# Mixing blocks of a streaming encoder: the recurrence chain one to two units earlier, a third pair of weight buffers, and moved gate products and transposes

**Profile.** One profiled execution on the slowest core, in us unless ns is written; L12 is line 12 of the kernel. 1 busy time (PEld: TensorE's weight loads), 2 busy tenths in 40 slices (PEclk: granted clock), 3 DMA queues, 4 the chain that ended last, 5 costly groups with the idle time before them and its releaser, 6 DMA issues.

```text
span 2065.9 us, 34148 instructions
## 1 busy us (share of the span) xinstructions
PE 1958.5 (95%) x11697; PEld 1855.7 (90%) x11697; DVE 1569.2 (76%) x2251; ACT 1072.6 (52%) x2053; POOL 404.9 (20%) x370
## 2 busy tenths in 40 slices
PE   6789999999997899999999999999999899999997
PEld 6778788788786689999999899999999899999997
DVE  6757868678689798778887977777777877777776
ACT  5555454654644555555555545444445544444443
POOL 2526637546476100100000001000000100000000
PEclk9989999999999999999999999999999999999999
DMA  6767686686774697767877887657767765555553
GB/s 185 204 192 227 195 260 203 197 265 199 218 234 134 186 335 248 238 203 246 268 247 223 287 273 211 193 173 234 230 183 242 248 201 175 178 174 175 177 176 125
DMA packets 368591, 442.17 MB, mean 214 GB/s; under 512 B 24640, under 2 KB 298592, under 8 KB 368448
## 3 DMA queue, kind: packets, MB, share of 16 engines
q1 hardware_dynamic: 366560, 434.64, 68.2%
q0 software_dynamic: 1888, 5.67, 0.8%
HBM read 346.00 MB, written 94.32 MB: 213 GB/s over the span
## 4 chain that ended last, share of the span: by engine, by line
PE 69%; DVE 11%; issue 7%; POOL 6%; ACT 3%; DMA 2%; SPq 0%; POOLq 0%; DVEq 0%; ACTq 0%
PE results L2112 20%; PE tail L2112 15%; PE scores_a L2112 15%; PE aux L2112 9%; PE results L1893 8%; DVE w_lo L1397 2%; DVE xc L1456 1%; DVE hn_lo L1544 1%; POOL prob L949 1%; PE aux L2016 1%; ACT w_hi L987 1%; POOL xrow L920 1%; POOL xrow L922 1%; POOL xrow L918 1%; DMA hacc<-h_scratch 1%
## 5 line engine op out<-in xcount | busy, mean ns | idle before, releaser
L1069 ACT ACTIVATE w_hi<-w_raw 128x512 fp32r<-128x512 f32 (+1 forms) x424 | 299.3, 729 | 335.8 <-PE results L2112 161.7
L1554 DVE TENSOR_TENSOR w_lo<-w_raw,w_hi 128x512 fp32r<-128x512 f32 (+1 forms) x424 | 341.8, 825 | 24.7 <-ACT w_hi L1069 24.5
L1893 PE MATMUL results<-xg_hi,w_hi 128*128 128x448 f32 (+1 forms) x560 | 211.5, 378 | 28.5 <-DVE w_lo L1397 21.9
L1893 PE MATMUL results<-xg_hi,w_lo 128*128 128x448 f32 (+1 forms) x560 | 201.1, 359 | 0.0
L1893 PE MATMUL results<-xg_lo,w_hi 128*128 128x448 f32 (+1 forms) x560 | 201.0, 359 | 0.0
L987 ACT ACTIVATE w_hi<-raw 128x1024 fp32r<-128x1024 f32 x110 | 116.5, 1059 | 162.2 <-PE results L1893 159.9
L1397 DVE TENSOR_TENSOR w_lo<-raw,w_hi 128x1024 fp32r<-128x1024 f32 x110 | 158.1, 1437 | 50.9 <-ACT w_hi L987 50.9
L2112 PE MATMUL results<-hn_hi,w_hi 128*128 128x348 f32 x576 | 187.1, 325 | 7.1 <-ACT held L1304 1.9
L2112 PE MATMUL results<-hn_hi,w_lo 128*128 128x348 f32 x576 | 185.1, 321 | 0.0
L2112 PE MATMUL results<-hn_lo,w_hi 128*128 128x348 f32 x576 | 185.1, 321 | 0.0
L2112 PE MATMUL scores_a<-hn_hi,w_hi 128*128 128x348 f32 x480 | 155.2, 323 | 0.5 <-DVE hn_lo L1544 0.4
(11 more groups left out here) (292 smaller groups left out, 5589.5 us busy)
## 6 DMA issues: line engine op xcount, KB each, us to landing
w_raw<-s_raw SPq DMA_DIRECT2D x120, 512.0 KB, 4.0
w_raw<-in_w_up SPq DMA_DIRECT2D x144, 256.0 KB, 4.1
w_raw<-in_w_down SPq DMA_DIRECT2D x144, 256.0 KB, 3.6
w_lo<-s_scratch SPq DMA_DIRECT2D x72, 512.0 KB, 4.2
w_hi<-s_scratch SPq DMA_DIRECT2D x144, 256.0 KB, 3.5
raw<-in_w_in SPq DMA_DIRECT2D x70, 512.0 KB, 5.0
s_raw<-xrow SPq DMA_DIRECT2D x46, 512.0 KB, 5.5
s_scratch<-w_lo SPq DMA_DIRECT2D x36, 512.0 KB, 5.3
```

Of the source, the lines that this page charges most:

```text
L1069: nc.scalar.activation(ring(w2_hi, u, ks[0], len(ks)), raw_slots(u, ks[0], len(ks)), ACT.Copy)\
L1554: nc.vector.tensor_tensor(w2_lo[u.s][:, PHYS[ks[0]]:PHYS[ks[0]] + len(ks), :], raw_slots(u, ks[0], len(ks)), ring(w2_hi.bitcast(F32), u, k ...
L1893: last = nc.tensor.matmul(out, wt, x(kx), start=(start and i == 0 and part == 0), stop=(stop and i == len(ks) - 1 and part == 2))
```

**Starting point.**

- median of 3 runs: 2066.34 us (2063.78 to 2070.09)
- the profiled execution: its time, its span: 2067.69 us, 2065.9 us
- TensorE matmul, busy: 1958.5 us (95%)
- VectorE, busy: 1569.2 us (76%)
- ScalarE, busy: 1072.6 us (52%)
- GpSimd, busy: 404.9 us (20%)
- 267 to 411 us (about one middle block): matmul, VectorE, ScalarE, GpSimd busy: 136.06, 104.71, 79.53, 80.47 us
- 554 to 730 us (the last block): the same: 157.08, 141.50, 88.75, 84.54 us

**Task.**

```python
z = rmsnorm(x, norm_mix_g) @ w_in              # 1024 -> q 512 | k 128 | v 128 | u 512 | gate 512
attn_out = banded attention over chunks of 64 (q, k, v), with sinks
xc = conv_b + sum(conv_w[j] * upad[:, j:j + t] for j in range(4))
r = sigmoid(xc @ wa + ba);  i = sigmoid(xc @ wx + bx)        # block diagonal, 8 heads
log_a = -8 * r * softplus(-lam);  a = exp(log_a)
bt = sqrt(-expm1(2 * log_a)) * (i * xc)
h_t = a_t * h_{t-1} + bt_t                                    # scan over time
lru_out = gelu(gate) * h
h = x + concat(attn_out, lru_out) @ w_out
y = h + square(relu(rmsnorm(h) @ w_up)) @ w_down              # then a final rmsnorm
```

**Modification.** The exponentials, the Newton step, the drive, the scan, the mixing product and its low part move to earlier units of each engine's loop (`EXPS` to `LOWS`; before, they were 5 and 6 with the tanh at 6 and 7, 6 and 7, 8 and 9, 9 and 10, 10 and 11, and 12 and 13). A third pair of weight buffers lies in the attention part of the mixing operand's memory, and the splits of the input projection run three units ahead in place of two. The results of the input projection go to four PSUM banks in place of two. The gate products are issued in the middle of the following unit's products in place of after a unit. The transposes of the next block's first rows come before the last transposes of the attention's probabilities. One sum on GpSimd moves behind the second half of `ix`.

```diff
 SUM_MADE = {"first": {"start": (0, 1), "ix0": (2,), "ix1": (3, 4), "scan": (5, 6), 1: (7,)},
-            "mid": {"start": (-2, -1, 0, 1), "ix0": (2, 3, 4), "ix1": (5,), "scan": (6, 7, 8), 0: (9,), 2: (10,), 3: (11,),
+            "mid": {"start": (-2, -1, 0, 1), "ix0": (2, 3), "ix1": (4, 5), "scan": (6, 7, 8), 0: (9,), 2: (10,), 3: (11,),
                     5: (12,), 6: (13,)},
...
 SOONER = ("mid",)
+EXPS, NEWTON, DRIVE, SCAN, MIXED, LOWS = (2, 4), (4, 5), (6, 7), (8, 9), (9, 10), (11, 12)
 YLAST = (3, 4, 5, 0, 1, 2)
...
+def w_slot(n):
...
+    return n % 3 if n < Z1 else n % 2
...
+def split_after(n):
...
+    if n == 21:
+        return 23, 24
+    return () if n == 11 else (n + 3,) if n < 11 else (n + 2,)
...
+        beside_mix = ExitStack()
+        beside_mix.enter_context(nc.sbuf_tensor("under_phase1", [P, 8 * D + 2 * KT * B1 + 2 * D + 5 * LT * B1 + LT * (B1 + 3) + KT * B1], F32))
+        w_hi.append(beside_mix.enter_context(nc.sbuf_tensor("w_hi2", [P, D], F32R)))
+        beside_mix.enter_context(nc.sbuf_tensor("under_mix", [P, KT * B1 - D], F32))
+        w_lo.append(beside_mix.enter_context(nc.sbuf_tensor("w_lo2", [P, D], F32R)))
+        beside_mix.close()
...
                 act.wait_ge(raw_in[g % 2], 32 * (loads + g // 2 + 1))
-                nc.scalar.activation(like_unit1(w_hi[n % 2], n % U1), raw_unit1(n % U1), ACT.Copy).then_inc(w_hi_done, 1)
+                nc.scalar.activation(like_unit1(w_hi[w_slot(n % U1)], n % U1), raw_unit1(n % U1), ACT.Copy).then_inc(w_hi_done, 1)
...
-                act.wait_ge(ready, blk.before(USES) + use_after(n))
-                split1(blk, n + 2)
+                for v in split_after(n):
+                    act.wait_ge(ready, blk.before(USES) + use_after(n))
+                    split1(blk, v)
...
                                                  bias=vec[:, at + j:at + j + 1]).then_inc(sig_done, 1)
-                    if u - blk.lag in (5, 6):
-                        h = u - blk.lag - 5
+                    if u - blk.lag in EXPS:
+                        h = EXPS.index(u - blk.lag)
                         act.wait_ge(sig_done, blk.before(8) + 4 * h + 4)
...
                             chain.n += 1
-                    if u - blk.lag in (6, 7):
-                        h = u - blk.lag - 6
                         act.wait_ge(act_chain, chain.base + chain.n)
...
                         deviation2(0)
-                    if u - blk.lag == 8:
+                    if u - blk.lag == NEWTON[1] + 1:
                         for h in range(2):
...
                             nc.scalar.activation(pair(rt, n, h), pair(rt, n, h), ACT.Sqrt, scale=4.0).then_inc(sqrt_done, 1)
-                    if u - blk.lag == 9:
+                    if u - blk.lag == 8:
+                        act.wait_ge(freed, 2 + blk.before(USES) + 2 * LT)
                         nc.scalar.activation(flat(gT, n), flat(gT, n), ACT.Gelu_apprx_tanh).then_inc(gelu_done, 1)
...
                                 nc.scalar.activation(krow[:, 1, :], aux[:, 1, 3 * P:4 * P], ACT.Copy).then_inc(vwin_copied, 1)
-                    if u - blk.lag in (10, 11):
-                        h = u - blk.lag - 10
+                    if u - blk.lag in MIXED:
+                        h = MIXED.index(u - blk.lag)
                         act.wait_ge(mixed, blk.before(2) + h + 1)
...
                         step1(blk, Z1 + r // 2)
+                if nxt:
+                    act.wait_ge(freed, 2 + blk.before(USES) + Z1 + 8)
+                    copy_x(nxt, 0)
                 attn_high(blk, rounds - 1)
...
                 else:
-
-                    act.wait_ge(freed, 2 + blk.before(USES) + Z1 + 8)
-                    copy_x(nxt, 0)
                     square_row(nxt, 0)
...
             row_diagonal(first, range(3))
+            split1(first, 2)
             act.wait_ge(setup_done, 2)
...
                 m = n % U1
-                nc.vector.tensor_tensor(like_unit1(w_lo[n % 2], m), raw_unit1(m), like_unit1(w_hi[n % 2].bitcast(F32), m),
+                nc.vector.tensor_tensor(like_unit1(w_lo[w_slot(m)], m), raw_unit1(m), like_unit1(w_hi[w_slot(m)].bitcast(F32), m),
                                         ALU.subtract).then_inc(w_lo_done, 1)
...
             def next_split(blk, n):
-                split1(blk, n + 2)
+                for v in split_after(n):
+                    split1(blk, v)
...
                 dve.wait_ge(ready, uses + u + 1)
-                z = banks[u % 2]
+                z = banks[u % 4]
                 if u < LT:
...
                         link(nc.vector.tensor_copy(uT[:, :, 0:3], uT[:, :, end:end + 3]))
-                    if u - blk.lag in (6, 7):
-                        h = u - blk.lag - 6
+                    if u - blk.lag in NEWTON:
+                        h = NEWTON.index(u - blk.lag)
                         q0, t, m = (pair(x, n, h) for x in (av, rt, xc))
...
                         link(nc.vector.scalar_tensor_tensor(q0, m, 2.0, q0, ALU.subtract, ALU.mult))
-                    if u - blk.lag in (8, 9):
-                        h = u - blk.lag - 8
+                    if u - blk.lag in DRIVE:
+                        h = DRIVE.index(u - blk.lag)
                         dve.wait_ge(sqrt_done, blk.before(2) + h + 1)
...
                         link(nc.vector.tensor_scalar(pair(av, n, h), pair(av, n, h), -2.0, -1.0, ALU.mult, ALU.add))
-                    if u - blk.lag in (9, 10):
-                        h = u - blk.lag - 9
+                    if u - blk.lag in SCAN:
+                        h = SCAN.index(u - blk.lag)
                         dve.wait_ge(scan_in, blk.before(2) + h + 1)
...
                         link(ins)
-                    if u - blk.lag in (10, 11):
-                        h = u - blk.lag - 10
+                    if u - blk.lag in MIXED:
+                        h = MIXED.index(u - blk.lag)
                         dve.wait_ge(gelu_done, blk.before(1) + 1)
...
                             nc.vector.tensor_copy(state[:, 24:28], carry[:, :]).then_inc(state_set, 1)
-                    if u in (12, 13):
-                        h = u - 12
+                    if u - blk.lag in LOWS:
+                        h = LOWS.index(u - blk.lag)
                         dve.wait_ge(lru_hi, blk.before(2) + h + 1)
...
             row_inverse(first)
+            split1(first, 2)
             dve.wait_ge(const_in, 5 * 16)
...
+            def gates(blk, j):
...
+                n = blk.n
+                pe.wait_ge(conv_done, blk.before(4) + j + 1)
+                for g in range(2):
+                    if j:
+                        pe.wait_ge(sig_done, blk.before(8) + 2 * j - 1 + g)
+                    elif g == 0:
+                        pe.wait_ge(std_done, blk.before(1) + 1)
+                    elif blk.first:
+                        pe.wait_ge(cache_copied, 2)
+                    nc.tensor.matmul(aux[:, g, 0:n], gate_w[:, g, j, :], tiles(xc, n)[:, j, :], start=True, stop=True)\
+                      .then_inc(gates_ready, 1)
...
                     pe.wait_ge(w_lo_done, units + u + 1)
-                    pe.wait_ge(freed, uses + u + 1)
+                    if u < 2 or u >= 4:
+                        pe.wait_ge(freed, uses + (u + 1 if u < 2 else u - 1))
                     if u == 0:
...
                     else:
-                        last = product(banks[u % 2][:, 0:n], u % 2, (P, 0), lambda k: xg_hi[:, k, 0:n],
-                                       lambda k: xg_lo[:, k, 0:n], [(c, c) for c in range(KT)])
+                        for cs in (range(4), range(4, KT)):
+                            last = product(banks[u % 4][:, 0:n], w_slot(u), (P, 0), lambda k: xg_hi[:, k, 0:n],
+                                           lambda k: xg_lo[:, k, 0:n], [(c, c) for c in cs], start=cs[0] == 0, stop=cs[0] == 4)
+                            if cs[0] == 0 and 2 <= u - blk.lag < 6:
+                                gates(blk, u - blk.lag - 2)
                     last.then_inc(ready, 1)
...
                         pe.wait_ge(const_in, 5 * 16)
-                    if 1 <= u - blk.lag < 5:
-                        j = u - blk.lag - 1
-                        pe.wait_ge(conv_done, blk.before(4) + j + 1)
-                        for g in range(2):
-                            if j:
-                                pe.wait_ge(sig_done, blk.before(8) + 2 * j - 1 + g)
-                            elif g == 0:
-                                pe.wait_ge(std_done, blk.before(1) + 1)
-                            elif blk.first:
-                                pe.wait_ge(cache_copied, 2)
-                            nc.tensor.matmul(aux[:, g, 0:n], gate_w[:, g, j, :], tiles(xc, n)[:, j, :], start=True, stop=True)\
-                              .then_inc(gates_ready, 1)
                     if blk.last and u == 8:
...
                         attend(blk, r - 1)
+                    if nxt and r == len(blk.rounds) - 1:
```

(3 more changed lines are left out.)

**Outcome.** Run time went down by 0.81%.

| | before | after |
|---|---|---|
| median | 2066.48 us (2063.78 to 2070.09, 4 runs) | 2049.69 us (2048.75 to 2050.71, 4 runs) |
| profiled execution: its span | 2065.9 us | 2047.2 us |
| VectorE, ScalarE, GpSimd busy | 1569.2, 1072.6, 404.9 us | 1579.4, 1086.2, 419.0 us |

The ratio is 0.9919, with a 95% interval of 0.9907 to 0.9932: 16.8 us less, where 2046 us (20 us less) was forecast.

The account below looks back on a forecast made before the run. The prediction took the tensor engine to set the end in the mixing blocks, with only its idle time to win: 25.7 us of old waits gone, about 6 us of new ones, so 20 us less, 2046 us, range 2036 to 2060 us.

Parts of the forecast that it names:

- A third pair of buffers and four banks nearly end the 21.3 us of waits for w_lo: TensorE's waits for w_lo, 21.3 us over all blocks, should nearly end, since a split may come a whole unit later.
- part of the `qT` waits: Of TensorE's 10.3 us of waits for qT, an unsized part should go, as the recurrence leaves VectorE one unit sooner.
- The three middle blocks, 11 us for `w_lo` and 6.7 us for `xc` and `xT`: In the three middle blocks, 11 us of w_lo waits and 6.7 us of xc and xT waits were counted as gain.
- 4.0 us for `xc` over all blocks: TensorE's 4.0 us of waits for xc before the gate products should be hidden behind half a unit.
- The first block, 6 us: The first mixing block was counted to gain 6 us.
- The last block, 2 us: The last mixing block was counted to gain only 2 us, with VectorE standing at the Newton step.
- stand 11 us at the Newton step for GpSimd's `ix`: In the last block VectorE would wait 11 us for GpSimd's ix; buffers and banks hide about two units of it.
- About 6 us come back as new waits, from ScalarE's switches and a busy VectorE: About 6 us of the gain lost again: ScalarE switches functions more often, VectorE is busy 105 of 144 us per block.
- 31.6 us: Sum of TensorE's old waits that the change aims at over all blocks, without qT.
- The strongest way to the other side, stalls of an in-order engine that outlast the buffers, 2074 us: VectorE's stalls at the Newton step occur in every block and cost more than the old waits: 2074 us; slower, chance 0.06.

**Why the prediction was right, and where it was not.**

**The cause.** Most of the gain comes from the third pair of weight buffers and the sooner recurrence together, and from neither by itself. With the rest of the change in place, the four combinations took:

| | old units | sooner recurrence |
|---|---|---|
| two pairs of buffers | 2067.28 us | 2073.98 us |
| three pairs | 2059.88 us | 2049.69 us |

Alone the buffers bring 7.4 us and the sooner recurrence costs 6.7 us; together they bring 17.6 us. VectorE has to make each unit's `w_lo`, take out each unit's result and do the recurrence, in order. Before, the scans stood near the end of the 14 units, and splits behind them came late: in a middle block two scans held VectorE from 349.60 to 353.97 us, the split behind them ended at 356.38 us, and TensorE, idle for 2.45 us, went on at 356.51 us. In all it waited 21.9 us for `w_lo`. A third pair alone lets TensorE run on, to wait for the last `qT` results instead (22.5 us). The sooner recurrence alone puts ScalarE's exponentials and tanh, with their table loads, and VectorE's Newton step ahead of splits that only two buffers cover, which brings a new stop of 2.2 us into each middle block: 36.3 us of waits for `w_lo` in all. With both, no wait for `w_lo` is left and that for `qT` stays at 10.7 us. With these two alone changed (and one sum on GpSimd in its new place) the kernel took 2052.01 us, 14.9 us less than the kernel before; the whole change gave 16.8 us. What the four banks add is open: with them beside those two the kernel took 2046.14 us, 5.9 us less, but on another chip and with overlapping intervals of the ratios (0.9886 to 0.9919, and 0.9899 to 0.9933 with two banks). The moved gate products and transposes on top of that cost 3.6 us (2049.69 us).

**The time, 2046 us with 2036 to 2060 us: right**, at 2049.69 us. The idle time of TensorE in the mixing blocks was most of what was given back (its listed waits fell by 15.5 us, and the MLP starts 19.05 us sooner in the profile), and the MLP took as long as before (1337.7 and 1338.1 us). That the sum came so near is partly luck: the first block missed its forecast by 8.5 us, and the 6 us that I had taken off for new waits of another kind covered most of that.

**"A third pair of buffers and four banks nearly end the 21.3 us of waits for w_lo": right about the waits, wrong about what their end gives.** I counted every microsecond of these waits as time, and credited the sooner recurrence only with part of the `qT` waits. With three pairs and the recurrence in its old units no wait for `w_lo` is left, but only 7.4 us are gained, since the waits for `qT` grow to 22.5 us. The sooner recurrence brings 10.2 us on top of the third pair (2059.88 less 2049.69), and by itself it loses 6.7 us. The banks are not needed for it: with two in place of four the changed kernel took 2051.35 us (ratio 0.9922, 0.9905 to 0.9938), a difference of 1.7 us that the runs don't resolve.

**The three middle blocks, 11 us for `w_lo` and 6.7 us for `xc` and `xT`: right in the sum.** By the starts of the blocks they took 141.75, 143.71 and 143.70 us before and 135.13, 137.36 and 138.42 us after: 18.3 us less. But the terms were off. I left out that the long stop for `w_lo` in each middle block was followed by some ten matmuls at the lower clock, 1.6 us in the block where I counted it. And I counted 4.0 us for `xc` over all blocks, for which no stage shows a gain: with the gate products back after their unit the waits for `xc` return (3.8 us), while the input projections stay within half a us in four blocks and are 1.4 us shorter in the last. VectorE, not the place of the gates, sets the pace there; that is my reading of it, and no run shows it.

**The first block, 6 us: wrong.** Start to start it took 117.87 us before and 120.34 us after. Its input projection gained 3.6 us, and its second half lost 6.1 us. I took the earlier transposes for a free filler of a wait for `xT` and did not ask when their rows arrive. In the first block the load is issued at 109.38 us, the transposes stood 4.26 us until it landed, and products behind them ran at a granted clock of 0.50. With gates and transposes in their old places this half took 57.53 us, as before the change (57.20 us), and the kernel 2046.14 us.

**The last block, 2 us: right in size, not in mechanism.** It took 2.1 us less. I expected VectorE to stand 11 us at the Newton step for GpSimd's `ix`, since I left GpSimd's own times where they were and put VectorE at the step near 610 us, 38 us into the block. The block itself begins 17.0 us sooner after the change (554.55 us in place of 571.55 us). Counted from its start, the product of the first half began 4.2 us sooner (597.54 us against 618.71 us), and VectorE came to the step only after 44 us (598.59 us). So it did not stand for the first half at all, and for the second 2.05 us, once:

```profile
597.54 3.11 POOL L959 TENSOR_TENSOR ix<-ix,xc 128x896 f32<-128x896 f32 x1
...
598.59 2.55 DVE L1606 TENSOR_SCALAR av<-av 128x896 f32<-128x896 f32 x1
...
606.58 2.48 POOL L959 TENSOR_TENSOR ix<-ix,xc 128x896 f32<-128x896 f32 x1
...
609.16 1.54 DVE L1608 SCALAR_TENSOR_TENSOR xc<-rt,av 128x896 f32<-128x896 f32 x1 [2.05 <-POOL ix L959]
```

**"About 6 us come back as new waits, from ScalarE's switches and a busy VectorE": wrong in size, and in part in kind.** In TensorE's lists 18.1 us are new: 5.1 us for `xg_lo`, 4.3 us for the rows of x, 3.8 us for `vT`, 2.1 us for `pT`, and 2.8 us that no engine released. Against them 33.3 us went, where I had counted 31.6 us: 21.9 us for `w_lo`, 4.1 us for `xc`, 2.9 us for `xT`, and 4.4 us for GpSimd's `prob`, which I had not counted; the 2.3 us for `rt` in the first block, which I had, stayed at 2.0 us. ScalarE does load its tables more often: at the sigmoid and exponential lines, 5 loads each before and 10 each after, 1.283 us each. With three pairs no wait for `w_lo` follows from them. The wait for `xg_lo` is VectorE's: at a block's start two weight splits, one of them a unit early, now stand ahead of it on VectorE:

```profile
280.06 3.28 DVE L1419 TENSOR_TENSOR w_lo<-raw,w_hi 128x1024 fp32r<-128x1024 f32 x2 [0.47 <-ACT w_hi L1008]
283.26 3.28 DVE L1430 SCALAR_TENSOR_TENSOR xg_lo<-xT,vec,xg_hi 128x448 fp32r<-128x448 f32 x3
```

TensorE then waits for `xg_lo` until 284.46 us, 1.59 us. No run took this wait away.

The Trainium skill, page "ScalarE: Activation LUTs", section "What ACT_TABLE_LOAD costs", gives 1283 ns for a load and puts a drain of about 1380 ns beside it. The trace has the same 1283 ns; a separate drain does not show: with two pairs of buffers and the sooner recurrence, the load at 324.44 us follows at once on the sigmoid that began at 323.79 us and ran 0.64 us, and the exponential starts 1.30 us after the load does.

**The strongest way to the other side, stalls of an in-order engine that outlast the buffers, 2074 us:** it did not occur with three pairs. With two pairs the kernel took 2073.98 us. That the figures agree is luck: mine was for the changed kernel with VectorE standing for `ix`, and there VectorE stood for `w_hi` behind ScalarE's exponentials.

**What to carry to other kernels.**

A wait of the bounding engine names what came last, not what to move: if the engine behind it works in order and is late as a whole, a deeper buffer moves the wait to the next thing that engine makes. Look at what stands between two of its urgent operations, and test depth and order together as well as apart, for here either alone gave less than half, or a loss. Work moved earlier to fill a wait must have its input by then in every block: check the first one, where its load is issued late.

**What the runs showed that I had not expected.**

In the kernel before, a stop of 2.45 us, released at 356.51 us, was followed by ten matmuls up to 0.37 us apart (0.20 us before and behind), at a granted clock of 0.57 over the stretch: the wait cost 4.1 us, not 2.45 us. But a stop of that length need not cost more than itself: with two pairs of buffers and the sooner recurrence, the granted clock stayed at 1.00 over the 3.8 us behind stops of 2.23 and 2.67 us. And two parts of one change, worth 7.4 us and minus 6.7 us apart, were worth 17.6 us together.
